# Expert token rows: an indirect DMA and transposes in place of selection products

## The edit

The normalised tokens are also written to a DRAM tensor `mixed`, from a queue of GpSimd. For each expert from the second on, TensorE multiplies `pick` by a column of token numbers (`row_numbers`), in the expert before and after its second down product; VectorE turns the result into int32 (`keep_numbers`); GpSimd issues one indirect DMA that fetches 128 rows of 4 KB into `rows_in` (`gather_rows`); and TensorE turns them with eight transposes (`turn_rows`) where the gather stood. Empty slots have the number 0 and fetch row 0. The first expert keeps its gather.

```diff
@@ -102,6 +102,8 @@
         comb = sb("comb", [P, E, TT])
         rank = sb("rank", [P, E, TT])
         peak = sb("peak", [P, 1])
+        token = sb("token", [P, TT])
+        idx = sb("idx", [P, 1], I32)
         wslot = sb("wslot", [P, 1])
         arena = sb("arena", [P, 12288])
 
@@ -147,6 +149,7 @@
         sg = view(2 * CH).rearrange("p (b n) -> p b n", b=2)
         hid = view(CH)
         raw_more = view(ITEM)
+        rows_in = view(D)
         yeh, yel = (a.rearrange("p k s -> p (k s)")[:, 0:D] for a in (chh, chl))
         back = chh.rearrange("p k s -> p (k s)")[:, D:D + SEQ]
         xeh = parts[:, 0, 0:KD * P].rearrange("p (k s) -> p k s", k=KD)
@@ -203,6 +206,8 @@
         sel_ok = sem("sel_ok")
         flag_ok = sem("flag_ok")
         pick_ok = sem("pick_ok")
+        idx_ps, idx_ok = sem("idx_ps"), sem("idx_ok")
+        mixed_out, rows_landed = sem("mixed_out"), sem("rows_landed")
         ye_high = sem("ye_high")
         wT_ps, wT_ok = sem("wT_ps"), sem("wT_ok")
         acc_ok = sem("acc_ok")
@@ -217,6 +222,7 @@
         block = ctx.enter_context(nc.Block())
 
 
+        mixed_d = nc.dram_tensor("mixed", [SEQ, D], F32, kind="Internal").ap()
         x_d = x[0].rearrange("(t p) d -> p t d", p=P)
         out_d = out[0].rearrange("(t p) d -> p t d", p=P)
 
@@ -382,8 +388,28 @@
             for n in range(4):
                 if n:
                     pool.wait_ge(tok_ok, 2 * n)
+                if n == 3:
+                    pool.dma_start(mixed_d.rearrange("(t p) d -> p t d", p=P), tok[:]).then_inc(mixed_out, 16)
                 for v, vec in enumerate((ln_g, ln_b)):
                     pool.dma_start(gb[:, v, :], vec[n // 2, n % 2:n % 2 + 1, :].to_broadcast([P, D])).then_inc(gb_in, 16)
+            pool.wait_ge(mixed_out, 16)
+
+            def gather_rows(g):
+
+                pool.wait_ge(idx_ok, g)
+                pool.wait_ge(xe_ps, g)
+                pool.indirect_dma_start(out=rows_in, out_offset=None, in_=mixed_d,
+                                        in_offset=bass.IndirectOffsetOnAxis(ap=idx[:, 0:1], axis=0)).then_inc(rows_landed, 16)
+
+            for g in range(1, E):
+                gather_rows(g)
+            pool.wait_ge(flag_ok, 1)
+            over = pool.value_load(flag[0:1, 0:1], min_val=0, max_val=1)
+            with pool.If(over > 0):
+                for g in range(E, 2 * E):
+                    gather_rows(g)
+            with pool.Else():
+                pool.nop()
 
 
         @block.tensor
@@ -636,6 +662,21 @@
                     for t in range(TT):
                         last = pe.matmul(banks(2, 2)[:, k * P:(k + 1) * P], tok[:, t, k * P:(k + 1) * P],
                                          pick[:, t, :], start=(t == 0), stop=(t == TT - 1))
+                last.then_inc(xe_ps, 1)
+
+            def row_numbers(g):
+
+                pe.wait_ge(pick_ok, g + 1)
+                for t in range(TT):
+                    last = pe.matmul(ps[:, 7, SEQ + 1:SEQ + 2], pick[:, t, :], token[:, t:t + 1],
+                                     start=(t == 0), stop=(t == TT - 1))
+                last.then_inc(idx_ps, 1)
+
+            def turn_rows(g):
+
+                pe.wait_ge(rows_landed, g * 16)
+                for k in range(KD):
+                    last = pe.transpose(banks(2, 2)[:, k * P:(k + 1) * P], rows_in[:, k * P:(k + 1) * P], ident)
                 last.then_inc(xe_ps, 1)
 
             def combine(t, bank=6):
@@ -706,10 +747,11 @@
                             last = pe.matmul(ps[:, 7, SEQ:SEQ + 1], pick[:, t, :], comb[:, bass.ds(e, 1), t],
                                              start=(t == 0), stop=(t == TT - 1))
                         last.then_inc(wT_ps, 1)
+                    if c == 2 and not final:
+                        row_numbers(j + 1)
                 if not final:
                     turn_hid(NC - 1)
-                    pe.wait_ge(pick_ok, j + 2)
-                    gather()
+                    turn_rows(j + 1)
                 down(NC - 1)
                 if final:
                     pe.wait_ge(ye_ok, j * 2 + 2)
@@ -725,9 +767,9 @@
                 expert(j, j, first=(j == 0), final=(j == E - 1))
             over = pe.value_load(flag[0:1, 0:1], min_val=0, max_val=1)
             with pe.If(over > 0):
-                pe.wait_ge(pick_ok, E + 1)
                 pe.wait_ge(comb_ok, 2 * E + 1)
-                gather()
+                row_numbers(E)
+                turn_rows(E)
                 expert(E, 0, first=True)
                 with pe.Fori(E + 1, 2 * E - 1) as j:
                     expert(j, j - E)
@@ -1199,12 +1241,20 @@
             dve.wait_ge(tok_ok, 2 * 3)
             dve.tensor_scalar(res[:], tok[:], ALPHA, None, ALU.mult).then_inc(comb_ok, 1)
             dve.engine_nop().then_inc(flag_ok, 1)
+            chain.link(dve.tensor_tensor_reduce(out=hid[:, 0:P], in0=ident, in1=slots, scale=1.0, scalar=0.0,
+                                                op0=ALU.mult, op1=ALU.add, accum_out=token[:, 0:1]))
+            chain.link(dve.tensor_scalar(token[:, 1:2], token[:, 0:1], float(P), None, ALU.add))
             rest_piece(expert_w, 1)
 
             def rest_xe(n):
                 dve.wait_ge(xe_high, n)
                 dve.tensor_tensor(xel, banks(2, 2).rearrange("p (k s) -> p k s", k=KD), xeh.bitcast(F32),
                                   ALU.subtract).then_inc(xe_ok, 1)
+
+            def keep_numbers(g):
+
+                dve.wait_ge(idx_ps, g)
+                dve.tensor_copy(idx[:], ps[:, 7, SEQ + 1:SEQ + 2]).then_inc(idx_ok, 1)
 
             def gathered(j, t, bank=6):
 
@@ -1257,6 +1307,8 @@
                         dve.wait_ge(wT_ok, j + 1)
                         if not final:
                             picker(pick, e + 1, sel, pick_ok)
+                    if n == AT["down", 2] and not final:
+                        keep_numbers(j + 1)
                     if n % 2 == 0 and part == "down" and c < NC - 1:
                         rest_hid(c)
 
@@ -1289,6 +1341,7 @@
                 dve.tensor_scalar(rank[:], rank[:], -float(P), None, ALU.add).then_inc(rank_ok, 1)
                 dve.wait_ge(rank_ok, 1)
                 picker(pick, 0, sel, pick_ok)
+                keep_numbers(E)
                 for n in range(3):
                     rest_piece(expert_w, n, E)
                 rest_xe(E + 1)
```

## What the kernel has to compute

```python
def moe_swiglu(x, w_router, w_gate, w_up, w_down):
    logits = jnp.einsum('bsd,de->bse', x, w_router, preferred_element_type=jnp.float32)
    top_val, top_idx = lax.top_k(logits, TOP_K)
    gates = jax.nn.softmax(top_val, axis=-1)
    combine = jnp.einsum('bsk,bske->bse', gates,
                         jax.nn.one_hot(top_idx, N_EXPERTS, dtype=jnp.float32)).astype(x.dtype)
    out = jnp.zeros_like(x)
    for e in range(N_EXPERTS):
        out = out + combine[..., e:e + 1] * swiglu(x, w_gate[e], w_up[e], w_down[e])
    return out
```

## Baseline

| | |
|---|---|
| median of 3 runs | 1514.14 us (1513.48 to 1518.49) |
| profiled execution, its own time | 1513.14 us |
| its span in the profile | 1511.3 us |
| busy share: TensorE, VectorE, ScalarE, GpSimd | 98%, 77%, 61%, 0% |
| share of the chain that ended last: TensorE, VectorE, ScalarE | 93%, 3%, 1% |
| granted TensorE clock, mean | 0.99 |
| HBM read | 430.58 MB, 286 GB/s over the span |

### One profiled run, no edit

The page is one execution under the profiler, slowest core; times in us unless marked ns, Lnnn a source line. Parts: engine busy times, 40 slices in busy tenths (PEclk is TensorE's granted clock), DMA queues, the critical chain, the costliest instruction groups (busy, mean ns, idle before and its releaser), DMA issues.

```text
span 1511.3 us, 18861 instructions
## 1 busy us (share of the span) xinstructions
PE 1475.7 (98%) x7907; PEld 1255.3 (83%) x7912; DVE 1159.7 (77%) x861; ACT 923.7 (61%) x689; POOL 7.0 (0%) x16
## 2 busy tenths in 40 slices
PE   8999999999999999999999999999999999999995
PEld 7988999989977788888888888888888888888884
DVE  4677544564465788888899888888889889888887
ACT  4345343354444577777777777767777767776773
POOL 1000000000000000000000000000000000000000
PEclk9999999999999899999999999999999999999998
DMA  9645555555511599999999999999999999999991
GB/s 321 228 164 169 193 194 171 191 167 194 173 51 57 193 367 377 334 354 379 333 361 360 372 329 361 377 341 358 369 336 354 366 378 325 363 377 334 363 363 55
DMA packets 207139, 432.74 MB, mean 286 GB/s; under 512 B 6797, under 2 KB 54373, under 8 KB 207061
## 3 DMA queue, kind: packets, MB, share of 16 engines
q1 hardware_dynamic: 205764, 427.04, 79.2%
q0 software_dynamic: 1296, 4.62, 1.0%
HBM read 430.58 MB, written 1.05 MB: 286 GB/s over the span
## 4 chain that ended last, share of the span: by engine, by line
PE 93%; DVE 3%; ACT 1%; issue 1%; DMA 0%; SPq 0%; DVEq 0%; ACTq 0%
PE ps L407 29%; PE ps L409 28%; PE ps L408 28%; PE ps L637 2%; PE ps L665 2%; PE ps L566 1%; PE ps L592 1%; PE ps L578 1%; DMA raw<-in_a_w_in_dram 0%; PE ps L645 0%; PE ps L646 0%; DVE arena L1044 0%; DVE wl L947 0%; PE ps L621 0%; DVE stats L973 0%
## 5 line engine op out<-in xcount | busy, mean ns | idle before, releaser
L947 DVE TENSOR_TENSOR wl<-raw,wh 128x2048 fp32r<-128x2048 f32 x357 | 814.8, 2290 | 237.2 <-ACT wh L748 236.2
L748 ACT CAST wh<-raw 128x2048 fp32r<-128x2048 f32 x357 | 682.3, 1914 | 337.5 <-PE ps L409 334.9
L407 PE MATMUL ps<-wh,parts 128*128 128x512 f32 x1480 | 584.0, 395 | 2.4 <-DVE parts L1052 0.9
L409 PE MATMUL ps<-wh,parts 128*128 128x512 f32 x1480 | 576.7, 390 | 0.0
L408 PE MATMUL ps<-wl,parts 128*128 128x512 f32 x1480 | 575.9, 389 | 0.0
L407 PEld LDWEIGHTS ps<-wh,parts 128*128 128x128 f32 x1480 | 278.0, 188 | 62.0 <-issue 3.3
L409 PEld LDWEIGHTS ps<-wh,parts 128*128 128x128 f32 x1480 | 277.7, 188 | 59.0
L408 PEld LDWEIGHTS ps<-wl,parts 128*128 128x128 f32 x1480 | 278.1, 188 | 54.7
L407 PE MATMUL ps<-chh,wh 128*128 128x256 f32 x736 | 209.5, 285 | 5.1 <-DVE wl L947 4.0
L408 PE MATMUL ps<-chl,wh 128*128 128x256 f32 x736 | 209.0, 284 | 0.0
L409 PE MATMUL ps<-chh,wl 128*128 128x256 f32 x736 | 208.9, 284 | 0.0
(11 more groups left out here) (140 smaller groups left out, 649.2 us busy)
## 6 DMA issues: line engine op xcount, KB each, us to landing
raw<-in_moe_w_gate_dram SPq DMA_DIRECT2D x104, 1024.0 KB, 6.7
raw<-in_moe_w_up_dram SPq DMA_DIRECT2D x96, 1024.0 KB, 6.9
raw<-in_moe_w_down_dram SPq DMA_DIRECT2D x88, 1024.0 KB, 6.4
arena<-in_moe_w_down_dram SPq DMA_DIRECT2D x24, 1024.0 KB, 5.9
arena<-in_moe_w_up_dram SPq DMA_DIRECT2D x16, 1024.0 KB, 6.8
raw<-in_a_w_in_dram SPq DMA_DIRECT2D x12, 1024.0 KB, 12.3
raw<-in_kv_w_dram SPq DMA_DIRECT2D x12, 1024.0 KB, 5.2
raw<-in_ffn_w_gate_dram SPq DMA_DIRECT2D x11, 1024.0 KB, 5.3
```

Source lines behind the costliest of these rows:

```text
L407: pe.matmul(out, sh, mh, start=start, stop=False)
L409: return pe.matmul(out, sl, mh, start=False, stop=stop)
L748: act.copy(wh[:, phase.split(k), :], phase.raw(k)).then_inc(high_ok, 1)
L947: dve.tensor_tensor(wl[:, s, :], phase.raw(k), wh[:, s, :].bitcast(F32), ALU.subtract).then_inc(low_ok, 1)
```

## Forecast, written ahead of the run

TensorE was taken to set the expert part's time, with DMA nearly as full. From 1514.1 us, seven switches take 12.1 us and row numbers add 3.5 us, giving 1505.5 us; the range was 1501.5 to 1511 us.

## On the chip

Run time stayed within half a per cent, down by 0.46%.

| | before | after |
|---|---|---|
| median | 1514.26 us (1513.2 to 1518.49, 8 runs) | 1507.03 us (1506.44 to 1511.13, 8 runs) |
| profiled execution: span | 1511.3 us | 1505.5 us |

The ratio of after to before is 0.9954, with a 95% interval of 0.9941 to 0.9968: the changed kernel is 7.2 us faster, about 0.5%, and the interval leaves out 1.

What follows compares the result with a forecast made beforehand.

Steps and rivals of the forecast that it cites:

- That TensorE is the limit in the expert part: Over one whole expert of 124 us TensorE is busy throughout, VectorE for 109 us and ScalarE for 90 us.
- The newly exposed wait: Between two experts, TensorE idles about 1 us after the eight transposes until VectorE has subtracted the last hidden chunk.
- The gain at a switch: Between two experts, the last down product starts at 871.05 instead of 872.78 us: 1.73 us each, 12.1 us for seven.
- The row numbers: Four new one-column records per expert on TensorE cost 0.50 us, like the slot weights' product; seven cost 3.5 us.
- The fetch stays hidden: Rows are asked for tens of us before TensorE turns them, so their landing shouldn't be waited for.
- The way to a slower kernel: Full DMA: rows delay weights 2.95 us times seven, the copy adds 2.9 us, giving 1529 us; slower by over 0.3%: 0.06.
- The two small VectorE operations: At the start, they fall into VectorE's wait for the first expert's gather; no added time was counted.
- Transposes: Between two experts on TensorE, eight should take 0.88 us, since four took 0.44 us.

## Looking back

### Why the prediction was right, and where its sum was off

**The main cause.** The kernel became 7.2 us faster because the gather between two experts, 32 float32 matmul records and 3.74 us on a TensorE that was never idle, gave way to eight transposes of 1.04 us in all. Of these 2.7 us per switch only about 1.5 us came through. The time from the start of the last hidden chunk's turn to the first weight matmul after it fell from 3.93 to 2.42 us, because TensorE now stands idle for 0.95 us until VectorE has split that chunk (subtracted its rounded part), and starts afresh without the 0.24 us of overlap that it had behind the gather. The products that form the row numbers take 0.51 us of it back. The expert part shows the net: 987.49 us before, 980.24 us after, 1.04 us for each of seven switches.

**That TensorE is the limit in the expert part** held. It was busy for all of 124 us of an expert before. With the remaining wait taken away (the last hidden chunk split one weight piece earlier) the changed kernel took 1499.26 us, so VectorE, ScalarE and the DMA engines could follow a still faster TensorE.

**The newly exposed wait** was forecast at about 1 us per switch and measured at 0.95 us. Two runs show that it is the cause. With the transposes made twice the time stayed at 1507.12 us, since sixteen of them fit into it. With the split made earlier, 7.59 us of the expert part went away, 1.08 us per switch. The same earlier split in the kernel before gave 1514.28 against 1514.18 us, since the gather covered it there.

**The gain at a switch is the term that was mis-sized.** The prediction put it at 872.78 - 871.05 = 1.73 us, from the end of the gather before to the expected start of the last down product after, seven times 12.1 us. The expert part went from 987.49 us to 976.65 us without the row numbers, 10.84 us for seven switches and 1.55 us for one. The 872.78 us was the end of the gather's last record, as the chain counts it. The next matmul had started at 872.54 us already, since TensorE's records overlap by 0.24 us; after an idle stretch, as now, nothing overlaps. An end in one kernel was compared with a start in the other. From start to start the gain is 3.93 - 2.42 = 1.51 us. The forecast also lacked a stop of 0.08 us on TensorE, about 6 us after each gather, that the list of waits has seven times before and not after the change; with it, and with a second matmul that now follows the first after 0.34 us in place of 0.31 us, the sum is 1.56 us. Why the stop went away is open.

**The row numbers** were put at 0.50 us each, 3.5 us in all. Without them the expert part was 3.59 us shorter, 0.51 us each. That the size fitted is luck: it was taken as the duration of a like group of four records, which is neither its place on the chain (0.34 us) nor the slower matmuls behind it, and happens to be as long as both together.

**The fetch stays hidden**, as forecast. Without the copy and the indirect transfers the kernel took 1506.79 us, and the expert part 980.13 against 980.24 us. The first indirect transfer is issued at 564 us and its rows are turned at 623 us, and an indirect transfer took 7.3 us in the median to land. The page "DMA: Bandwidth & Descriptors" of the Trainium skill, in the section "Anatomy of one DMA — SWDGE (gpsimd) path", fits a DMA from GpSimd with 2.0 us and its bytes over 436 GB/s, which would be an estimate of 3.2 us for 0.52 MB. The measured landing is over twice that, while weight loads kept the DMA engines busy for 0.99 of the time, and the measurement decides here.

**The way to a slower kernel**, DMA engines so full that the rows push the weights back, didn't come true. Their share rose from 0.97 to 0.99 and the traffic from 354 to 363 GB/s over an expert, and TensorE waited for no landing. Without the fetch the share was 0.99 as well, at 360 GB/s, so most of the rise doesn't come from the rows; it fits an expert that uses the same weights in less time. As the prediction held, the weight loads are held back by their buffers: from 520 to 1500 us of the changed kernel their queue waited 822 us in sum for VectorE to free them.

**The two small VectorE operations** at the start were forecast to fall into the wait for the first gather, and they did: behind them and a weight remainder VectorE still stood idle for 2.75 us until ScalarE had rounded the gathered tokens.

**Transposes** were taken as 0.11 us each, from four in 0.44 us. Eight more of them lengthened the group from 1.04 to 1.91 us, 0.87 us or 0.11 us each, and with the split made earlier the next matmul started 0.79 us after the first of eight. The section "Part 4: PE-mode transpose" of the Trainium skill's page "TensorE: Matmul & The Clock Gate" tells of about 275 ns for a bf16 transpose in one kernel. The single records here agree (273 ns in the median, float32), but they overlap, and a sum of 0.27 us each would have been an estimate of 2.2 us, more than the 1.99 us from their start to the down product.

The forecast sum was 1505.5 us, 1.5 us under the measured 1507.0 us. The switches account for 1.3 us of that (12.1 - 10.84), and the rest is within the spread of the runs.

### What to carry to other kernels

When work is taken out between two dependent steps, look at what else was running under it: here a split on VectorE that 3.7 us of matmuls had covered came to light, and the wait for it kept over a third of the 2.7 us, and moving it one weight piece earlier gave 7.8 us more. Order that is worth nothing before a change can be worth as much as the change after it. Compare starts with starts: the end of the last record of a pipelined group lies later than the start of the next.

### What the runs showed that was not expected

Four records of one column stand for 0.34 us on the chain, but without them each expert was 0.51 us shorter (3.59 us over seven). The first weight matmul behind them takes 0.34 us in place of 0.23 us, and about 0.06 us is spread over the next ones.

The point at which the kernels enter the expert part varies between executions, and doesn't follow the edits as far as one profile of each shows: 508.33 us before, 509.69 us after, 508.08 us without the transfers, and 512.63 us without the row numbers. At this size of difference (2.3 us in the medians for 3.59 us in the expert part) the length of the stage itself says more than one median does.
